# A three-slot ring for the last output weights, two expert loads ahead, a split first gather and a divided end

**Trace summary.** The page is one execution under the profiler, slowest core; times in us unless marked ns, Lnnn a source line. Parts: engine busy times, 40 slices in busy tenths (PEclk is TensorE's granted clock), DMA queues, the critical chain, the costliest instruction groups (busy, mean ns, idle before and its releaser), DMA issues.

```text
span 2485.1 us, 30381 instructions
## 1 busy us (share of the span) xinstructions
PE 2338.4 (94%) x12133; PEld 1539.8 (62%) x12133; DVE 841.3 (34%) x1371; ACT 855.0 (34%) x1583; POOL 897.8 (36%) x395
## 2 busy tenths in 40 slices
PE   7999999999999998999899998999999999999997
PEld 5677777876677787778787776444444444444442
DVE  4132643122345437346443743112221112222223
ACT  4334444543444443453323643111111221212111
POOL 5465665875556567884344362000000000000000
PEclk9999999999999999999999998999999999999999
DMA  8666666576666563441222337999999999999996
GB/s 319 261 271 271 270 255 248 200 297 270 253 261 272 225 255 113 164 175 68 91 82 102 136 122 302 416 428 429 427 429 428 429 429 429 428 429 428 429 428 267
DMA packets 60806, 716.56 MB, mean 288 GB/s; under 512 B 11024, under 2 KB 11632, under 8 KB 17184
## 3 DMA queue, kind: packets, MB, share of 16 engines
q1 hardware_dynamic: 58800, 712.25, 70.2%
q10 hardware_dynamic: 1904, 2.86, 0.3%
HBM read 710.85 MB, written 4.24 MB: 288 GB/s over the span
## 4 chain that ended last, share of the span: by engine, by line
issue 39%; PE 16%; DVE 3%; ACT 2%; DMA 1%; DVEq 0%; POOLq 0%; POOL 0%; ACTq 0%
PE bank L373 5%; PE bank L383 2%; PE bank L427 2%; PE bank L437 1%; DMA weight_ring<-in_w_in_dram 1%; PE bank L512 1%; PE bank L518 1%; PE bank L615 1%; PE bank L516 1%; ACT w_hi_parts L2472 1%; PE bank L475 0%; PE bank L476 0%; PE bank L473 0%; PE bank L466 0%; PE bank L359 0%
## 5 line engine op out<-in xcount | busy, mean ns | idle before, releaser
L2159 POOL TENSOR_TENSOR weight_ring_parts<-weight_ring,w_hi_parts 128x1024 fp32r<-128x1024 f32 (+2 forms) x368 | 870.2, 2385 | 591.2 <-ACT w_hi_parts L2472 589.7
L2472 ACT ACTIVATE w_hi_parts<-weight_ring 128x1024 fp32r<-128x1024 f32 (+2 forms) x368 | 376.4, 1041 | 450.3 <-PE bank L2246 200.5
L1498 POOL TENSOR_TENSOR rms_out<-rms_in,minus_half 128x2 f32<-128x2 f32 x2 | 1.4, 696 | 964.2 <-DVE rms_in L1844 951.1
L1581 PE MATMUL bank<-weight_ring,qk_t 128*64 128x512 f32 x1024 | 227.5, 600 | 15.1 <-DMA weight_ring<-in_expert_w_up_dram 15.1
L2235 PE MATMUL bank<-w_hi_parts,h_t_parts 128*128 128x512 f32 (+1 forms) x768 | 214.2, 402 | 2.0 <-ACT w_hi_parts L2472 2.0
L2235 PE MATMUL bank<-w_hi_parts,x_res_parts 128*128 128x512 f32 (+1 forms) x768 | 198.7, 382 | 0.0
L2246 PE MATMUL bank<-weight_ring_parts,h_t_parts 128*128 128x512 f32 (+1 forms) x768 | 193.3, 380 | 0.0
L1581 PEld LDWEIGHTS bank<-weight_ring,qk_t 128*64 128x64 f32 x1024 | 77.6, 138 | 162.1 <-issue 162.1
L2235 PEld LDWEIGHTS bank<-w_hi_parts,h_t_parts 128*128 128x128 f32 x768 | 133.4, 190 | 46.7 <-issue 15.4
L2235 PEld LDWEIGHTS bank<-w_hi_parts,x_res_parts 128*128 128x128 f32 x768 | 140.8, 189 | 29.7
L2246 PEld LDWEIGHTS bank<-weight_ring_parts,h_t_parts 128*128 128x128 f32 x768 | 139.8, 188 | 28.5
(11 more groups left out here) (463 smaller groups left out, 3553.4 us busy)
## 6 DMA issues: line engine op xcount, KB each, us to landing
weight_ring<-in_w_in_dram SPq DMA_DIRECT2D x64, 2048.0 KB, 8.2
weight_ring<-in_ada_w_dram SPq DMA_DIRECT2D x48, 2048.0 KB, 11.6
weight_ring<-in_expert_w_gate_dram SPq DMA_DIRECT2D x32, 2048.0 KB, 26.9
weight_ring<-in_expert_w_up_dram SPq DMA_DIRECT2D x32, 2048.0 KB, 18.3
weight_ring<-in_expert_w_down_dram SPq DMA_DIRECT2D x32, 2048.0 KB, 24.0
weight_ring<-in_w_out_dram SPq DMA_DIRECT2D x24, 2048.0 KB, 8.7
proj<-in_expert_w_gate_dram SPq DMA_DIRECT2D x16, 2048.0 KB, 26.8
proj<-in_expert_w_up_dram SPq DMA_DIRECT2D x16, 2048.0 KB, 15.6
```

What stands on the lines that cost most here:

```text
L1581: last = mm(bank[side][s, :], m.xg[:, 8 * j + k, s], weights(hu + e, 8)[:, k, :], start=j == 0 and k == 0, stop=j == 1 and k == 7)
L2159: nc.gpsimd.tensor_tensor(weights(split, True), weights(split, False), rounded(split).bitcast(f32), ALU.subtract)\
L2472: A_(rounded(split), weights(split, False), ACT.Copy).then_inc(w_hi_ready, 1)
```

**Old kernel.**

| | us |
|---|---|
| median of three runs | 2490.97 |
| the three runs | 2488.7, 2491.8, 2490.97 |
| profiled execution | 2486.91 |
| its span in the profile | 2485.1 |
| granted TensorE clock, mean | 0.982 |

**Reference program.**

```python
h = rmsnorm_2(x, norm1_g[l]) * (1.0 + sc1) + sh1
x = x + g1 * hybrid_mixer(h, w_in[l], ..., w_out[l])       # concat(...) @ w_out
h = rmsnorm_2(x, norm2_g[l]) * (1.0 + sc2) + sh2
x = x + g2 * hierarchical_moe(h, ..., expert_w_gate[l], expert_w_up[l], expert_w_down[l])
return rmsnorm_2(x, final_norm_g)

def expert_block(args):                                     # 32 experts, D_FF = 512
    xb, e = args
    hid = jax.nn.silu(xb @ w_gate[e]) * (xb @ w_up[e])
    return hid @ w_down[e]
```

**Change tried.**

1. `OUT_RING = 3`: the halves of `w_out` go to slot h % 3 of the ring. `HALVES.free` follows: half 3 waits for piece 4 of the output projection, half 4 for 8, half 5 for 14, half 6 for 16, half 7 for 20 (before: none, 4, 8, 14, 16 for halves 3 to 7).
2. Expert load 5 goes to ring slot 3 ahead of half 2, and expert load 4 to ring slot 2 behind half 7, once piece 23 is done. `moe_sync` leaves both out, and load 3 now waits for the last piece.
3. The first pair's gather is cut: quarters 0 and 1, gate products j = 0, quarters 2 and 3 with what follows them, gate products j = 1. DVE makes the next pair's one-hot rows after those.
4. In the last pair the scatter of pair 14 stands between gate and up products.
5. The last scatter uses banks 6, 7, 0, 1, 2, 3 and again 6, 7.
6. Of the last eight tiles ACT scales three; POOL and DVE have multiplied these by `final_norm_g` before the power is there. The stores go out in the order 3, 0, 4, 1, 5, 2, 6, 7.

```diff
--- before.py
+++ after.py
@@ -78,6 +78,7 @@
 AHEAD = 2
 WIDE = 1024
 HI_RING = 4
+OUT_RING = 3
 
 OUT_HALVES = ((0, 1), (1, 1), (0, 0), (1, 0), (2, 1), (2, 0), (3, 1), (3, 0))
 
@@ -142,7 +143,7 @@
             for j in (0, 1):
                 self.take(("w2", p, j), j, ("piece", Q2 + 8 * p + 4 * j + 4), count, user)
         for h in range(8):
-            self.take(("o2", h), h % RING, ("piece", O2 + FREED2[h]), count, user)
+            self.take(("o2", h), h % OUT_RING, ("piece", O2 + FREED2[h]), count, user)
 
     def take(self, key, slot, done, count, user):
         count[slot] += 16
@@ -306,12 +307,15 @@
         if n == 2:
             sp.wait_ge(m.r_done, 4 * TT)
             sp.wait_ge(m.oc_done, 2 * TT)
+            sp.dma_start(m.slots[5], a["expert_w_up_2"][1, 0]).then_inc(m.x_in[5], 16)
         if n == 6:
 
             sp.wait_ge(m.o_used, LAYERS * PER["o"] + 16 + 1)
             sp.wait_ge(m.mod_out, 16 * 24)
             sp.dma_start(m.g1, m.mod[:, 2 * D:3 * D].partition_broadcast(P)).then_inc(m.rows_in, 16)
         half(("o2", n), wo[OUT2[n][0], OUT2[n][1]], U)
+    sp.wait_ge(m.pc_used, O2 + FREED2[5])
+    sp.dma_start(m.slots[4], a["expert_w_up_2"][0, 0]).then_inc(m.x_in[4], 16)
 
 
 def second_gpsimd(nc, m, pool, split_to, x_scaled):
@@ -1401,6 +1405,10 @@
 R_IOTA, R_I4, R_I32, R_UT, R_ONE, CR = 0, 64, 68, 100, 228, 356
 
 
+LAST_BANKS = (6, 0, 2, 6)
+BY_SCALAR_LAST, BY_VECTOR_LAST = (0, 1, 2), (3, 4, 5, 6, 7)
+
+
 def per_round(name):
 
     return PREP.get(name, 0) + PAIRS * PERP[name] - (PREP.get(name, 0) if name in ("tx", "gm") else 0)
@@ -1427,6 +1435,7 @@
     m.sca, m.scb = m.PB_r[:, :, :, :].rearrange("p a t n -> p (a t n)")[:, 2 * S:3 * S], pb[:, 3 * S:4 * S]
     m.ye_lo = m.QK_r[:, 8:16, :].rearrange("p k n -> p (k n)")
     m.fng = m.slots[0][:, 0:D]
+    m.xg3 = m.slots[1][:, 0:3 * U].rearrange("p (i n) -> p i n", n=U)
 
     rq = m.ropeq[:, :, :, :].rearrange("p t h n -> p (t h n)")
     cbf = m.cb[:, :, :].rearrange("p k n -> p (k n)")
@@ -1467,7 +1476,9 @@
             sp.wait_ge(m.rounds_ready, 1)
             rounds = sp.value_load(m.rounds[0:1, 0:1], min_val=1, max_val=4)
             before = src
-        if n == 5:
+        if n in (4, 5):
+            continue
+        if n == 3:
             sp.wait_ge(m.pc_used, O2 + 32)
         if n == NS:
             continue
@@ -1499,6 +1510,11 @@
 
     root(1, 0, 2)
 
+    pool.wait_ge(m.rounds_ready, 1)
+    rounds = pool.value_load(m.rounds[0:1, 0:1], min_val=1, max_val=4)
+    pool.wait_ge(m.rows3_in, 16)
+    pool.wait_ge(m.first_added, rounds)
+    nc.gpsimd.tensor_tensor(m.xg3[:, 0:2, :], m.X[:, :, 0:U], m.fng[:, 0:U].unsqueeze(1).to_broadcast([P, TT, U]), ALU.mult).then_inc(m.gained, 1)
     root(2, 0, 2)
 
 
@@ -1518,10 +1534,10 @@
     rounds = pe.value_load(m.rounds[0:1, 0:1], min_val=1, max_val=4)
     pe.wait_ge(m.h2_ready, 1)
 
-    def gather(tx, gm):
+    def gather(tx, gm, quarters=range(4)):
 
         pe.wait_ge(m.oh_ready, gm)
-        for q in range(4):
+        for q in quarters:
             pe.wait_ge(m.tx_copied, tx.now())
             ps = bank[2 + (tx.n - 1) % 2]
             for i in range(4):
@@ -1530,6 +1546,8 @@
                     last = mm(ps[:, i * P:(i + 1) * P], H[:, t, k * P:(k + 1) * P], m.gm[:, t, :], start=t == 0, stop=t == TT - 1)
             last.then_inc(m.tx_ready, 1)
             tx.next()
+        if quarters[-1] < 3:
+            return
         pe.wait_ge(m.tx_copied, tx.now())
         pe.wait_ge(m.gm_ready, gm)
         ps = bank[2 + (tx.n - 1) % 2]
@@ -1540,15 +1558,17 @@
         last.then_inc(m.tx_ready, 1)
         tx.next()
 
-    def scatter(sc, chunks, rp):
+    def scatter(sc, chunks, rp, spread=False):
 
         for c in chunks:
             pe.wait_ge(m.ye_split, rp * 4 + c + 1)
             for t in range(TT):
-                pe.wait_ge(m.sc_used, sc.now())
+                if not spread or c in (0, 3):
+                    pe.wait_ge(m.sc_used, sc.now() - (4 if spread and c == 3 else 0))
                 place = m.sca[:, t * P:(t + 1) * P]
-                mm(bank[6 + t][:, :], place, m.ye_hi[c], start=True, stop=False)
-                mm(bank[6 + t][:, :], place, m.ye_lo[:, c * U:(c + 1) * U], start=False, stop=True).then_inc(m.sc_ready, 1)
+                to = bank[(LAST_BANKS[c] if spread else 6) + t]
+                mm(to[:, :], place, m.ye_hi[c], start=True, stop=False)
+                mm(to[:, :], place, m.ye_lo[:, c * U:(c + 1) * U], start=False, stop=True).then_inc(m.sc_ready, 1)
                 sc.next()
 
     def weights(n, k):
@@ -1568,9 +1588,14 @@
             tx = Tally(r * per_round("tx") + PREP["tx"] + p * PERP["tx"], 1)
             first, last_pair = isinstance(p, int) and p == 0, isinstance(p, int) and p == PAIRS - 1
             sc = Tally(r * per_round("sc") + (p - 1) * 8, 1) if not first else None
+            opening = Tally(r * per_round("tx"), 1) if first else None
 
             for side in (0, 1):
+                if side and last_pair:
+                    scatter(sc, range(4), rp - 1)
                 for j in (0, 1):
+                    if first and side == 0:
+                        gather(opening, r * per_round("gm") + 1, range(2 * j, 2 * j + 2))
                     if side == 0:
                         pe.wait_ge(m.tx_copied, tx.now() - 2 + 2 * j)
                     arrived(hu)
@@ -1585,7 +1610,7 @@
                             if k == 7:
                                 last.then_inc(m.hu_used, 1)
                     hu += 2
-            if not first:
+            if not first and not last_pair:
                 scatter(sc, range(4), rp - 1)
             pe.wait_ge(m.hid_ready, rp + 1)
             pe.wait_ge(m.tx_copied, tx.now())
@@ -1618,10 +1643,9 @@
                 hu += 2
             if last_pair:
                 pe.wait_ge(m.sca_ready, (r + 1) * PAIRS)
-                scatter(sc, range(4), rp)
+                scatter(sc, range(4), rp, True)
 
     with pe.Fori(0, rounds) as r:
-        gather(Tally(r * per_round("tx"), 1), r * per_round("gm") + 1)
         body(r, 0)
         with pe.Fori(1, PAIRS // BODY - 1) as q:
             body(r, q)
@@ -1691,9 +1715,16 @@
             for t in range(TT if c < 3 else 1):
                 n = 2 * c + t
                 act.wait_ge(m.sc_used, 2 + (r + 1) * per_round("sc") - 8 + n + 1)
+                if n == 1:
+                    act.sem_inc(m.first_added, 1)
                 if n >= 2:
                     act.wait_ge(m.x_part, r * 7 + n - 1)
                 A_((m.hs, m.hid)[t], X[:, t, c * U:(c + 1) * U], ACT.Square, accum_out=m.ssx[:, 0, t, c:c + 1]).then_inc(m.x_part, 1)
+    act.wait_ge(m.gained, 2)
+    act.wait_ge(m.rms_ready, LAYERS * PER["rout"] + 5)
+    for i, n in enumerate(BY_SCALAR_LAST):
+        c, t = divmod(n, TT)
+        A_(X[:, t, c * U:(c + 1) * U], m.xg3[:, i, :], ACT.Copy, scale=m.rms[:, t:t + 1]).then_inc(m.out_scaled, 1)
 
 
 def moe_vector(nc, m, dve, AX, steps0):
@@ -1787,12 +1818,12 @@
             gates()
         V.tensor_tensor(g4(m.gg), g4(m.gm), wide(m.gt), ALU.mult).then_inc(m.gm_ready, 1)
 
-    def scattered(sc):
+    def scattered(sc, spread=False):
         for c in range(4):
             for t in range(TT):
                 dve.wait_ge(m.sc_ready, sc.next())
                 x = X[:, t, c * U:(c + 1) * U]
-                V.tensor_tensor(x, x, bank[6 + t][:, :], ALU.add).then_inc(m.sc_used, 1)
+                V.tensor_tensor(x, x, bank[(LAST_BANKS[c] if spread else 6) + t][:, :], ALU.add).then_inc(m.sc_used, 1)
 
     def weighted(rp):
 
@@ -1811,16 +1842,18 @@
     def pair(r, p):
         rp = r * PAIRS + p
         first, last_pair = isinstance(p, int) and p == 0, isinstance(p, int) and p == PAIRS - 1
-        dve.wait_ge(m.hu_used, HU2 + rp * 12 + 2)
+        dve.wait_ge(m.hu_used, HU2 + rp * 12 + (4 if first else 2))
         if last_pair:
             V.tensor_scalar(m.ps[:, :, 0:32], m.ps[:, :, 0:32], -float(SLOTS), None, ALU.add).then_inc(m.ps_ready, 1)
             dve.wait_ge(m.ps_ready, r + 1)
         at = slice(2, 4) if first else slice(0, 2) if last_pair else bass.ds(2 * p + 2, 2)
         one_hot(at, r * per_round("gm") + 2 + p)
+        if last_pair:
+            scattered(Tally(r * per_round("sc") + (p - 1) * 8))
         dve.wait_ge(m.silu_ready, rp + 1)
         dve.wait_ge(m.hu_used, HU2 + rp * 12 + 8)
         V.tensor_tensor(m.hid, m.hs, bank[1][:, :], ALU.mult).then_inc(m.hid_ready, 1)
-        if not first:
+        if not first and not last_pair:
             scattered(Tally(r * per_round("sc") + (p - 1) * 8))
         weighted(rp)
 
@@ -1834,7 +1867,7 @@
         with dve.Fori(1, PAIRS - 1) as p:
             pair(r, p)
         pair(r, PAIRS - 1)
-        scattered(Tally(r * per_round("sc") + (PAIRS - 1) * 8))
+        scattered(Tally(r * per_round("sc") + (PAIRS - 1) * 8), True)
 
     dve.wait_ge(m.sc_used, rounds * per_round("sc") + 2)
```

(14 more changed lines are left out.)

**Estimate beforehand.** The expert weight stream (428 GB/s) was taken to set the pace, with PE binding the chain ahead of it. Terms 11.3 + 2.8 - 1.6 = +12.5 us on 2490.97 gave 2503.5 us, range 2495 to 2508.

**Effect.** New time over old: 1.0051, so slower.

Seven runs of the changed kernel gave a median of 2503.69 us (2493.28 to 2508.42), seven of the kernel before 2488.7 (2486.43 to 2492.12). The ratio is 1.0051, 95% interval 1.0032 to 1.0069: +12.7 us of 2491, with 8.0 and 17.2 as the ends. The forecast was +12.5 us and 2503.5. That the two medians agree to 0.2 us is luck: the seven runs of the kernel before lie 2.3 us under the 2490.97 from which the forecast started, and the two medians are 15.0 us apart. The profiled execution took 2501.05 us, its span 2499.3 us, 14.2 more than in the earlier trace rows.

What follows compares the result with a forecast made beforehand.

Steps and rivals of the forecast that it cites:

- Part 1: Output projection: g1, issued late behind half 5, stalls DVE and PE before piece 16; +11.3 us, bounds +3.4 and +12.2.
- The clock: Output projection: PE at half clock after the stall costs 2.1 us, bounds 0 (after a short 3.4 us stall) and 3.
- overtaking: Output projection: g1 passes the half and lands 4.2 us after issue, PE standing 3.4 us instead of 9.2; chance 0.13.
- Part 2: First expert pair: the cut gather delays second products and PE's releases by 2.9 us; +2.8 us, bounds 0 and +3.5.
- Early loads give nothing: First expert pair: the 9.8 us of early loads come back as stream idle time, because PE's releases bind.
- Parts 3 and 4: Last pair and end: moved scatter, spread banks, DVE's extra product and divided scaling together -1.6 us, bounds -4.3 and 0.
- spread banks: End: scattering into more banks removes three gaps of 0.23 us between DVE's additions, a gain of 0.7 us.
- moved scatter: Last pair: scatter ahead of up products removes PE's 2.07 us weight wait, less 0.8; gain 1.3 us, bounds 0 and 2.1.
- collision of DVE and POOL: End: DVE's extra product beside POOL's power is charged 0.6 us, bounds 0 and 0.7.
- the division: End: dividing the scaling readies tiles sooner, but stores are limited by transfer rate; gain 0.2 us, bounds 0 and 1.5.
- early loads in full: First pair: stream, not release, sets the end, giving -9.8 us; chance 0.06 with late g1, 0.07 if g1 passes the half.
- Rival (a): Output projection: g1 overtakes the half, making that stretch 3.4 to 4 us and the total +5, 2496 us; chance 0.13.

Runs made afterwards that it cites:

- e1: Kernel before with only the read of g1 issued behind the weight half that waits for piece 14: +13.7 us, ratio 1.0055.
- e2: Kernel before with SP waiting for piece 14 but issuing g1 ahead of the weight half: +5.7 us, ratio 1.0023.
- e5: Kernel before with only the first pair's gather cut in two around the gate products: +4.5 us, ratio 1.0018.
- e3: Changed kernel with g1 issued ahead of the half that waits for piece 14; against the kernel before +0.2 us, ratio 1.0001.
- e4: Kernel before with the three-slot ring and two early expert loads, g1 ahead of its half, old gather and end: -0.7 us, ratio 0.9997.
- e9: Kernel before with half the first pair's gather left out, three-slot ring, two early loads, g1 ahead of its half: -4.2 us, ratio 0.9983.
- e10: Kernel before with moved scatter, spread banks, three-slot ring and two early loads, g1 ahead of its half, gather whole: -4.0 us, ratio 0.9984.
- e12: Kernel before with 4 of 64 first-pair gather matmuls kept, plus three-slot ring and two early loads: -1.5 us, ratio 0.9994.
- e6: Kernel before with the new end alone (moved scatter, spread banks, divided scaling): -2.5 us, ratio 0.9990.
- e7: Kernel before with moved scatter and spread banks alone, scaling undivided: -2.2 us, ratio 0.9991.
- e11: Kernel before with only 4 of 64 matmuls of the first pair's gather kept: -1.7 us, ratio 0.9993.

**Why the prediction was right, point by point.**

**The bound.** PE kept its waits for weights, 26.3 us, and the stream its 429 GB/s. PE is idle for these 26.3 us later on and still holds the stream in the first pair, since it hands out the slots.

**Part 1: +11.3 forecast, 11.6 in the trace, 11.5 in e1.** The issue behind piece 14, the queueing behind the half (g1 landed 10.3 us behind the issue of its half at 1461.37, forecast 10.35), DVE's 1.29 us and the 9.2 us by which piece 16 starts late came out as worked out. The clock was mis-sized: it took 2.5 us, not 2.1, and after the short stop of e2 1.7, not 0 to 1. DVE's additions, which I had at 5.50 us, took 1.41; they stood in no sum. The choice between landing late and overtaking, on which the forecast rested, was taken from the 178 KB row that also needed 9.3 us; e1 and e2 show that it was right to read that row as a queue. By the Trainium skill (DMA: Bandwidth & Descriptors, Queues, rings and completion order) a DMA engine takes descriptors in ring order while completion over 16 engines need not be in order. Here, in two traces out of two, the later megabyte landed 2.5 us behind the half, near the 2.45 us of its own transfer.

**Part 2: +2.8 forecast, +3.9 in the trace, +3.1 in e5.** I had the first products 2.6 us sooner and the second 2.9 later. In e5 it is 2.7 and 2.9, in the changed kernel 1.6 and 4.0. The stream is dry for 8 us at the first products and 4 to 5 us behind, for which I had said 6. Loads 16 and 17 were forecast for 1604 and came at 1605.93; 0.6 us of that is the stage ahead of A and 0.3 the start. The other 1.1 us was in no term: the first products start 36.5 us behind C, and 35.4 in e3, and what differs is PE's clock. By windows of 2 us, of after 12 and 14 us behind C, and of before 14 and 16 us behind C (the granted clock is the third from last):

```profile
1531.38:1533.38 2.00, 0.73 (x5) 0.50 (x6) 1.80 (x3) 0.00 (x0) 0.00 (x0) 0.83 1.00 426
1533.38:1535.38 2.00, 1.06 (x5) 0.69 (x5) 0.69 (x1) 1.35 (x4) 0.00 (x0) 0.50 0.96 410
```

```profile
1521.17:1523.17 2.00, 1.05 (x8) 0.85 (x8) 0.69 (x1) 1.60 (x4) 0.00 (x0) 0.93 0.94 401
1523.17:1525.17 2.00, 2.00 (x11) 2.00 (x11) 0.33 (x2) 0.80 (x3) 0.69 (x1) 0.50 1.04 442
```

In both the router waits for other engines there, and the clock falls to 1.2 GHz. In after it falls 13.3 us behind C, where without a stall ahead it was 14.7 to 15.7, and it is back some 2 us later than in e5, so that the first half gather takes 6.43 us against 5.74. With g1 first (e3) the pair is as late as in e5, 2.9 us; with the late g1 and the old gather (e1) the pair is already 0.8 us late, and after the short stall of e2 it isn't late. So it is the long stall, 60 us before the fall, that goes with it; by which way it shifts the fall of the clock, no run shows. Nor is it shown that this lateness makes the 0.8 us by which C to E is longer than in e5: in e1 the same lateness didn't reach E, and the column repeats to 1.1.

**Early loads give nothing: right, with at most about 1 us of slack.** The traces of e4, e9, e10 and e12 put them at 0.4 to 1.2 us of the 9.8.

**Parts 3 and 4: -1.6 forecast, -1.9 in the trace, -2.5 and -2.2 in e6 and e7.** The spread banks gave 0.96 (0.7 forecast: eight additions in 4.86 us, and in the trace of before from 2468.50 to 2474.32, 5.82). The moved scatter gave 1.3 in the trace (1.3; from E to the first of the eight additions 10.74 us before and 9.45 in after), and by the same stretch 2.9 against the traces with 12.4 us, where I had put no more than 2.1: the term left out the clock behind the wait. The collision of DVE and POOL cost 0.3, not 0.6, and the division gave 0, not 0.2. From E on this makes -1.3 - 0.96 + 0.3, about the -1.9 of the trace. By the Trainium skill (VectorE: DVE Perf Modes, Two Vector instructions with no wait between them) a second SBUF input of VectorE is read through an interface shared with GpSimd. The 1.07 us in place of 0.69 agree with a collision of that kind.

**The sum.** The parts alone, as timed, give 13.7 + 4.5 - 0.7 - 2.5 = +15.0, the change +12.7: the same within their intervals. The stages of the traces give 11.6 + 3.9 - 1.9 = +13.6 where 12.5 was forecast. The mechanism held in every part; how near the total came is partly luck, with an interval 9 us wide. The rival on the other side, early loads in full, is refuted by e3 and e4. Rival (a), overtaking, is refuted by e1.

**What to carry to other kernels.**

In front of a queue that works in order, ask of each wait that becomes longer which small transfer stands behind it and who needs that next; a row that is wanted soon is issued ahead of any bulk transfer that may wait, since the bytes ahead of it cost more (5.6 us here) than the wait itself (3.6). Loads made earlier shorten a stream only if their slots are also given back earlier: compare the releases with the end of the stream before counting a byte (9.8 us of early transfers gave at most 1.2 here), and look for the engine that hands out the slots, even if it idles later. An order in which two engines overlap on halves is not improved by cutting it, if each part then waits for the other engine's last copy.

**What the runs showed of the hardware that I had not expected.**

In lost clock a short stop of PE can cost two thirds of what a long one costs. Behind 3.44 us of idling (e2) piece 16 ran at the lower level, 1.2 GHz, for 1.7 us of loss, and behind 8.99 us for 2.5. But the length of the stop alone doesn't settle it. The kernel before has eight stops of 2.7 us ahead of up products; behind five of them the products took 8.6 to 8.8 us, and behind three 7.09, as if PE hadn't stopped. One of each, from before:

```profile
1732.53 7.09 PE L1581 MATMUL bank<-weight_ring,qk_t 128*64 128x512 f32 x32 [2.70 <-DMA weight_ring<-in_expert_w_up_dram]
2202.38 8.63 PE L1581 MATMUL bank<-weight_ring,qk_t 128*64 128x512 f32 x32 [2.71 <-DMA weight_ring<-in_expert_w_up_dram]
```

What decides between the two no run here shows, so such a loss has to be read from the trace. Taking work from PE can be no gain when it leaves PE waiting: with 60 of 64 matmuls gone (e11) the products behind started 3.5 us sooner and took 2 us longer.

VectorE's two additions of the first column took 5.50 us in the kernel before, while GpSimd split weights in operations of 2.39 to 2.48 us one after the other, and 1.41 us in the changed kernel and 1.42 in e1, where GpSimd stood idle. It is the same in the other traces: 5.5 us with GpSimd at work in ten of them, 1.4 in e2 without. The GpSimd of the changed kernel at that place:

```profile
1465.22 2.34 POOL L2194 TENSOR_TENSOR weight_ring_parts<-weight_ring,w_hi_parts 128x1024 fp32r<-128x1024 f32 x1 [0.34 <-ACT w_hi_parts L2507]
1479.55 2.39 POOL L2194 TENSOR_TENSOR weight_ring_parts<-weight_ring,w_hi_parts 128x1024 fp32r<-128x1024 f32 x1 [11.99 <-ACT w_hi_parts L2507]
```

So 4.1 of the 5.50 us go with GpSimd's work; nobody waited for them in either kernel. ACT also worked during the slow pairs and not during the fast ones, so the traces alone don't single GpSimd out. The products just ahead, with one input in PSUM, took 1.29 us in both kernels, beside GpSimd or not.
